# Query tiles zero-padded to both heads of a pair, so that scores use the whole array

## What was changed

qT gets a second copy: for head h the tile holds that head's 64 rows in `qT[:, h, :]` and zeros in the other head's 64 rows (written once, at the start). A score matmul then reads all 128 rows of kT and of `qT[:, h, :]`. The rotary addition for queries becomes two 64-row additions on GpSimd, each issued with a wait for GpSimd's previous instruction; the projection's copy in the neighbourhood branch becomes two 64-row copies on ScalarE. Keys are written as before. The weight ring has 8 slots in place of 10, which makes room for the larger qT.

```diff
--- before.py
+++ after.py
@@ -23,7 +23,7 @@
 OFF_GC = 7680
 OFF_ML = 8192
 EPS = 1e-6
-NW = 10
+NW = 8
 
 class Sched:
     def __init__(self, nc):
@@ -37,6 +37,7 @@
         self.waited = {e: {} for e in self.eng}
         self.state = {}
         self.dsem = {}
+        self.alone = False
 
     def _wait(self, e, tok):
         if tok is None:
@@ -87,8 +88,12 @@
                         d[k] = t
         self.state[new] = [None, d]
 
-    def op(self, e, fn, reads=(), writes=()):
+    def op(self, e, fn, reads=(), writes=(), alone=False):
         self.deps(e, reads, writes)
+        if e == "pool" and (alone or self.alone) and self.cnt[e]:
+            self._wait(e, ("s_pool", self.sem[e], self.cnt[e], "self"))
+        if e == "pool":
+            self.alone = alone
         ins = fn(self.eng[e])
         self.cnt[e] += 1
         ins.then_inc(self.sem[e], 1)
@@ -362,7 +367,10 @@
     vA_cms = [sb("vA", [128, 16, 256], BF16) for _ in range(2)]
     vAs = [c_.__enter__() for c_ in vA_cms]
     with ExitStack() as es_:
-        qTs = [es_.enter_context(sb("qT", [128, S], BF16)) for _ in range(2)]
+        qTs = [es_.enter_context(sb("qT", [128, 2, S], BF16)) for _ in range(2)]
+        for i, q_ in enumerate(qTs):
+            for h in range(2):
+                sch.op("dve", lambda e: e.memset(q_[64 - 64 * h:128 - 64 * h, h, :], 0.0), writes=[("qz", i, h)])
         kTs = [es_.enter_context(sb("kT", [128, S], BF16)) for _ in range(2)]
         multi = es_.enter_context(sb("multi", [128, 8 * 23 * 64], BF16))
         ropeC = multi[:, 0:4096].bitcast(F32)
@@ -489,8 +497,15 @@
                                                   stop=True), reads=[("qb", iq), "perm"], writes=[bkey(by)])
                 sch.op("dve", lambda e: e.tensor_tensor(out=t2[:, :], in0=banks[by][:, :], in1=ropeS[:, sl],
                                                         op=ALU.mult), reads=[bkey(by), ("ropeS", 0), ("ropeS", 1)], writes=[("t2", i2)])
-                sch.op("pool", lambda e: e.tensor_tensor(out=dst[:, sl], in0=t1[:, :], in1=t2[:, :], op=ALU.add),
-                       reads=[("t1", i1), ("t2", i2)], writes=[(dn, slot, tb)])
+                if which:
+                    sch.op("pool", lambda e: e.tensor_tensor(out=dst[:, sl], in0=t1[:, :], in1=t2[:, :], op=ALU.add),
+                           reads=[("t1", i1), ("t2", i2)], writes=[(dn, slot, tb)])
+                    return
+                for h in range(2):
+                    r_ = slice(64 * h, 64 * h + 64)
+                    sch.op("pool", lambda e: e.tensor_tensor(out=dst[r_, h, sl], in0=t1[r_, :], in1=t2[r_, :],
+                                                             op=ALU.add),
+                           reads=[("t1", i1), ("t2", i2)], writes=[(dn, slot, h, tb)], alone=True)
             return [c0, c1], late
 
         def fin_chunks(hf, jj, tb):
@@ -546,8 +561,14 @@
                 wv, wk = wq.get(idx[wname])
                 b = dbank()
                 mm_group(b, lambda c: wv[:, c, jj * 128:jj * 128 + 128], lambda c: hT[:, c, sl], 0, 8, [wk])
-                sch.op("act", lambda e: e.activation(out=dst[:, sl], in_=banks[b][:, :], func=AF.Copy),
-                       reads=[bkey(b)], writes=[(dn, jj, tb)])
+                if which:
+                    sch.op("act", lambda e: e.activation(out=dst[:, sl], in_=banks[b][:, :], func=AF.Copy),
+                           reads=[bkey(b)], writes=[(dn, jj, tb)])
+                else:
+                    for h in range(2):
+                        r_ = slice(64 * h, 64 * h + 64)
+                        sch.op("act", lambda e: e.activation(out=dst[r_, h, sl], in_=banks[b][r_, :], func=AF.Copy),
+                               reads=[bkey(b)], writes=[(dn, jj, h, tb)])
                 if jj == 1 and tb == 3:
                     wq.release(idx[wname])
             return f
@@ -726,18 +747,20 @@
                 p = ps[ip]
                 keys = set()
                 for (kt, q0, nq, scol, segs) in st:
-                    keys |= {("qT", slot, t) for t in tbs(q0, nq)} | {("kT", slot, t) for t in tbs(kt * 128, 128)}
+                    keys |= {("qT", slot, h, t) for h in range(2) for t in tbs(q0, nq)}
+                    keys |= {("kT", slot, t) for t in tbs(kt * 128, 128)}
 
                 def fs(pe):
                     for (kt, q0, nq, scol, segs) in st:
                         k0, qq = tok(kt * 128), tok(q0)
                         for h in range(2):
                             m = pe.matmul(banks[SB + h][:, scol:scol + nq],
-                                          lhsT=kT[h * 64:(h + 1) * 64, k0:k0 + dil * 127 + 1:dil],
-                                          rhs=qT[h * 64:(h + 1) * 64, qq:qq + dil * (nq - 1) + 1:dil],
+                                          lhsT=kT[:, k0:k0 + dil * 127 + 1:dil],
+                                          rhs=qT[:, h, qq:qq + dil * (nq - 1) + 1:dil],
                                           start=True, stop=True)
                     return m
-                sch.op("pe", fs, reads=sorted(keys), writes=[bkey(SB), bkey(SB + 1)])
+                sch.op("pe", fs, reads=sorted(keys) + [("qz", slot, 0), ("qz", slot, 1)],
+                       writes=[bkey(SB), bkey(SB + 1)])
                 lo = st[0][3]
                 hi = st[-1][3] + st[-1][2]
                 sv = psall[:, SB * 512:(SB + 2) * 512].rearrange("p (h x) -> p h x", h=2)[:, :, lo:hi]
@@ -1000,15 +1023,15 @@
                     ip = ring_next("p", NPB)
                     p = ps[ip]
                     ncol = st[-1][4] + 64 * st[-1][2]
-                    keys = [("qT", jj, b)] + sorted({("kT", jj, t // 4) for (t, _, _, _, _) in st})
+                    keys = [("qT", jj, 0, b), ("qT", jj, 1, b), ("qz", jj, 0), ("qz", jj, 1)] + sorted({("kT", jj, t // 4) for (t, _, _, _, _) in st})
 
                     def fs(pe):
                         for (t, u0, n, s0, off) in st:
                             q0 = 512 * b + 64 * u0
                             for h in range(2):
                                 m = pe.matmul(banks[SB + h][:, off:off + 64 * n],
-                                              lhsT=kT[h * 64:(h + 1) * 64, 128 * t:128 * t + 128],
-                                              rhs=qT[h * 64:(h + 1) * 64, q0:q0 + 64 * n], start=True, stop=True)
+                                              lhsT=kT[:, 128 * t:128 * t + 128],
+                                              rhs=qT[:, h, q0:q0 + 64 * n], start=True, stop=True)
                         return m
                     sch.op("pe", fs, reads=keys, writes=[bkey(SB), bkey(SB + 1)])
                     sv = psall[:, SB * 512:(SB + 2) * 512].rearrange("p (h x) -> p h x", h=2)[:, :, 0:ncol]
```

## The program it belongs to

```python
q = _rope_partial(_heads(parts[3 * g], DIL_HEADS), pos)      # (B, 8, S, 64)
k = _rope_partial(_heads(parts[3 * g + 1], DIL_HEADS), pos)
# banded: queries in blocks of 64, keys gathered with stride = dilation
s = jnp.einsum('nbqd,nbkd->nbqk', qb, kw) * (hd ** -0.5)
...
# neighbourhood branch, on the 32 x 64 token grid
sc = jnp.einsum('bhrqd,bhrjkd->bhrqjk', q5, k_rows) * (hd ** -0.5)
```

## Baseline

| | us |
|---|---|
| time, median of 3 runs | 1151.49 (1149.78 to 1152.03) |
| profiled execution | 1148.0 |
| its span, slowest core | 1146.5 |
| TensorE busy | 1010.7 (88%) |
| VectorE busy | 659.3 (58%) |
| ScalarE busy | 508.8 (44%) |
| GpSimd busy | 380.5 (33%) |
| TensorE busy, 125 to 160 us (dilation 1) | 33.8 of 35 |
| TensorE busy, 195 to 230 us (dilation 4) | 33.3 of 35 |
| TensorE busy, 265 to 300 and 300 to 335 us (dilation 16) | 30.4 and 29.5 of 35 |
| TensorE busy, 600 to 700 us (neighbourhood branch) | 92.2 of 100 |
| TensorE busy, 960 to 1100 us (merge stage) | 140.0 of 140 |
| TensorE waiting for a weight DMA, in all | 12.5, one wait |

### Its profile

One profiled execution on the slowest core, in us unless ns is written; L12 is line 12 of the kernel. 1 busy time (PEld: TensorE's weight loads), 2 busy tenths in 40 slices (PEclk: granted clock), 3 DMA queues, 4 the chain that ended last, 5 costly groups with the idle time before them and its releaser, 6 DMA issues.

```text
span 1146.5 us, 19234 instructions; the slowest of 8 cores (1141.4 to 1146.5 us)
## 1 busy us (share of the span) xinstructions
PE 1010.7 (88%) x6256; PEld 496.5 (43%) x6256; DVE 659.3 (58%) x821; ACT 508.8 (44%) x763; POOL 380.5 (33%) x334
## 2 busy tenths in 40 slices
PE   3479999999889999888989987877799999999995
PEld 2244655554455554643344433322244444444442
DVE  4376457568774678665668676767732222222276
ACT  4375654333346444434555654544332222222474
POOL 0146143345464434555331112111233434333200
PEclk9799999999999999988899998989899999999998
DMA  8799031120231302823111114200440406200187
GB/s 235 166 141 109 7 38 19 19 38 1 34 42 16 41 1 38 109 43 59 30 30 20 19 20 48 27 1 1 56 56 1 56 1 73 40 1 1 55 284 267
DMA packets 66080, 64.27 MB, mean 56 GB/s; under 512 B 2688, under 2 KB 59008, under 8 KB 65920
## 3 DMA queue, kind: packets, MB, share of 16 engines
q0 software_dynamic: 55200, 30.41, 22.1%
q1 hardware_dynamic: 10784, 32.64, 9.2%
HBM read 85.06 MB, written 8.39 MB: 82 GB/s over the span
## 4 chain that ended last, share of the span: by engine, by line
PE 71%; DVE 9%; DMA 8%; issue 6%; ACT 4%; POOL 2%; SPq 0%; DVEq 0%; ACTq 0%; POOLq 0%
PE psall L414 35%; PE psall L335 22%; PE psall L735 3%; PE psall L788 3%; PE psall L1033 3%; DMA xs<-x 3%; DVE t L985 3%; DMA accn<-x 2%; DMA rp<-rpbg 2%; PE psall L488 1%; DVE pA L1022 1%; PE psall L1009 1%; DMA ring<-w_in 1%; POOL multi L644 1%; DVE on L1216 1%
## 5 line engine op out<-in xcount | busy, mean ns | idle before, releaser
L414 PE MATMUL psall<-hT,ring 128*128 128x512 bf16 x1536 | 378.9, 391 | 17.4 <-DMA ring<-w_in 12.5
L414 PEld LDWEIGHTS psall<-hT,ring 128*128 128x128 bf16 x1536 | 143.3, 100 | 201.4 <-issue 62.5
L335 PE MATMUL psall<-hT,ring 128*128 128x512 bf16 x768 | 183.1, 382 | 3.9 <-DVE tF L980 2.7
L1157 DVE TENSOR_TENSOR tt<-psall,sg 128x512 f32<-128x512 f32 x96 | 66.2, 692 | 180.5 <-ACT sg L1146 173.2
L1146 ACT ACTIVATE sg<-psall,mb_sb 128x512 f32<-128x512 f32 x96 | 65.8, 688 | 176.1 <-PE psall L335 176.1
L414 PE MATMUL psall<-ring,hT 128*128 128x256 bf16 x1024 | 134.0, 281 | 7.5 <-ACT vA L436 4.8
L480 DVE TENSOR_TENSOR t<-psall,multi 128x512 f32<-128x512 f32 x96 | 66.1, 689 | 99.5 <-ACT multi L475 74.1
L414 PEld LDWEIGHTS psall<-ring,hT 128*128 128x128 bf16 x1024 | 107.3, 116 | 36.4 <-issue 18.2
L492 POOL TENSOR_TENSOR qT<-t,t 128x512 bf16<-128x512 f32 x48 | 65.1, 1356 | 157.7 <-DVE t L490 131.0
L335 PEld LDWEIGHTS psall<-hT,ring 128*128 128x128 bf16 x768 | 75.4, 98 | 96.2 <-issue 7.0
L985 DVE RECIPROCAL t<-t 128x256 f32<-128x256 f32 x64 | 109.7, 1734 | 1.3 <-ACT t L978 0.2
(11 more groups left out here) (103 smaller groups left out, 1217.3 us busy)
## 6 DMA issues: line engine op xcount, KB each, us to landing
ring<-w_in POOLq DMA_DIRECT2D x44, 512.0 KB, 7.5
xs<-x SPq DMA_DIRECT2D x16, 512.0 KB, 5.3
out<-on SPq DMA_DIRECT2D x16, 512.0 KB, 3.8
accn<-x SPq DMA_DIRECT2D x8, 512.0 KB, 12.2
accd<-x SPq DMA_DIRECT2D x8, 512.0 KB, 12.8
rp<-rpbg SPq DMA_DIRECT2D x16, 224.0 KB, 2.6
ring<-w_mem POOLq DMA_DIRECT2D x4, 512.0 KB, 5.7
ring<-w_out POOLq DMA_DIRECT2D x4, 512.0 KB, 18.2
```

The source lines that it names most:

```text
L335: m = pe.matmul(banks[bank_i][0:ncols, 0:n_], lhsT=wv[:, c, col0:col0 + ncols], rhs=r, start=(c == 0), stop=(c == nchunk - 1))
L414: m = pe.matmul(banks[bank][:, cols], lhsT=lhs_fn(c), rhs=rhs_fn(c), start=(c == 0), stop=(c == 7))
L1157: sch.op("dve", lambda e: e.tensor_tensor(out=tts[b][:, :], in0=banks[3 + b][:, :], in1=sgs[b][:, :], op=ALU.mult), reads=[bkey(3 + b), (" ...
```

## A guess before measuring

TensorE was taken to bound the stages where the change acts. Scores +28 us, two slots fewer +5 and doubled writes +1 gave a forecast of 1185 us, between 1167 and 1200, with slower at 0.93.

## Measured

New time over old: 1.043, so slower.

The changed kernel takes 1201.8 us (median of 10 runs), the kernel before 1150.78 us (10 runs); the ratio is 1.043, 95% interval 1.0414 to 1.0446. By the median the kernel is 51 us slower, 17 us more than forecast and just outside the range; by the ratio it is 49.5 us slower, which puts it on the edge of the range.

A forecast was written before the change was run, and what follows sets the result against it.

The forecast's parts named there:

- The two heads stream at the same time in the kernel before, and the change sets them one behind the other: Score matmuls on TensorE: a pair's two heads lose their simultaneous streams; at most about 0.1 us per step is saved.
- Each step grows by 0.3 us with dilation 4, 0.9 with 16, 0.1 with 1: Dilated windows, TensorE: +10 us over 32 steps of dilation 4, +14 over 16 of dilation 16, +3.5 over 32 of dilation 1.
- A fifth of this vanishes in idle stretches: Of about +36 us of added TensorE score work, a fifth vanishes, mostly in the dilation-16 windows, leaving +28 us.
- +8 us in the neighbourhood branch: Neighbourhood branch, 80 score steps: +0.2 us of stream less 0.1 us saved on each, about +8 us of TensorE.
- The score forecast as a whole, +28 us: Score matmuls in dilated windows and neighbourhood branch: about +36 us of TensorE, +28 us after idle stretches take a fifth.
- +5 us for two slots fewer: Merge stage: twice the third gate weight is requested about 6 us before use and lands after 7.5 us, +5 us.
- +1 us for the doubled writes: Doubled 64-row additions and copies lie on engines that are half idle: +1 us.
- The way to the other side that the prediction named: Gathered steps held by weight loads, tile switches above 0.1 us: whole-array form saves some, about 1147 us; faster given 0.04.

The follow-up runs named there:

- the third part: The kernel before with only the writing of the queries changed (doubled 64-row additions, each issued alone, and doubled copies): 1164.23 us, ratio 1.011.

## Afterwards

### Why the direction was right and the size wrong

The main cause. About half of the 51 us is the form of the score matmul in the dilated windows. Whole-array scores alone, in the kernel before, took 1176 us for 1150, and the windows grew by 26.0 us. Two 64-row matmuls in different halves of the array stream side by side; two whole-array ones stream one behind the other. That doubling is dear only where the stream is slow, and it is slow where queries are gathered. With neighbouring query columns and nothing else changed, the whole-array kernel took 1145.7 us; with neighbouring keys and gathered queries it stayed at 1178.2 us. Most of the other half is the merge stage with its two weight slots fewer: 18.9 us of the slowest core's 51, and 16.8 us when nothing but the slots was changed. The rest is 3.9 us in the neighbourhood branch and 3.6 us before the first window. The Trainium skill ("TensorEngine Tiling (Array Packing)", Key Properties) states that different tiles run matmuls in parallel; the trace agrees, with 0.39 us for two matmuls of 512 columns in two tiles and 0.59 to 0.60 us for two whole-array ones.

The step of the prediction that failed is the price of the two slots: +5 us, where the merge stage lost 18.9 us. These 14 us are most of the 17 us that the forecast lacked. The windows came out some 4 to 5 us above their share of it and the branch some 4 us below, which cancelled, and nothing had been put down for the 3.6 us before the first window. The prediction had a gate weight requested about 6 us ahead of its use and landing after 7.5 us. The request came only 2.8 us ahead, the landing took up to 11.6 us, and the half clock behind the wait was not in the sum.

Step by step, as the prediction put it:

- The two heads stream at the same time in the kernel before, and the change sets them one behind the other: right, by the figures just given.
- Each step grows by 0.3 us with dilation 4, 0.9 with 16, 0.1 with 1: right. Measured 0.80 for 0.49, 1.93 for 1.08, and 0.44 for 0.32 (dilation 1, from its steps in the two timelines). 32, 16 and 32 steps of these are 9.9 + 13.6 + 3.8 = 27.3 us, where the windows grew by 26.0 us with the scores alone.
- A fifth of this vanishes in idle stretches, mostly in the dilation-16 windows: wrong in place. In the windows 26.0 of 27.3 us arrived at the end, also in the dilation-16 ones, where TensorE was busy only 30 of 35 us. What vanished was the branch's part.
- +8 us in the neighbourhood branch: about right as added work, wrong as time. With whole-array scores alone TensorE was busy 5.9 us more there (251.9 for 246.0 us, means over eight cores), and the branch took 298.9 us for 299.2: all of it went into idle time, of which TensorE had 53 us. The saving was larger than one change of shape in some steps: where a score step follows a whole-array cross-attention matmul, the change takes away two, and from the score step before it to this one TensorE takes 4.76 us for 4.74; where the second score step follows a matmul on half of the columns, it takes 2.81 us for 2.71. The score forecast as a whole, +28 us, came out at +26 by luck, since the errors in the windows and in the branch cancelled.
- +5 us for two slots fewer: the mechanism was right, the size less than a third of what the slowest core lost (+18.9 us in the merge stage after the change, +16.8 us with the slots alone). The sum took the median landing of 7.5 us less 6 us of head start, twice. Three things were off. First, the head start: TensorE is done with the last of the three old gate weights 6.2 us before it is ready for the missing one (at 923.3 and 929.5 us on core 0), but GpSimd begins the request only behind its last addition for the tile, at 926.6 us, and 2.8 us are left, at the first of the two waits on all eight cores. With this alone the term would have been 4.7 us twice (an estimate from the median landing). Second, the landing varies between cores: the first wait was 3.0 to 3.1 us on three cores, where the weight landed 5.9 us after the request, and 4.3 to 8.8 us on the other five, where it took 7.1 to 11.6 us, and the metric is the slowest core. Three such loads are requested together and all cores do so at nearly the same time; that they crowd each other is argued from this, not shown. Third, after such waits TensorE ran at half clock (the lower of its two levels, 1.2 GHz): the granted clock was 0.81 in the 18 us around the 8.8 us wait, and the group of eight behind it took 3.46 us in place of 1.89. On core 0, 14.4 us of waits and 3.3 us of slow groups right behind them make 17.7 of the 18.9 us. One slot more in the merge stage alone took both waits away, brought the stage back to 251.4 us and took 11 us off the slowest core.
- +1 us for the doubled writes, since they lie on engines that are half idle: wrong as it stands, though little of it reached the changed kernel. With only the writes doubled the kernel took 1164.2 us, 13 us more. GpSimd had been busy 33% of the span, but it holds the t1 buffer of the rotary product while it adds, and in the dilation-16 windows of the second half, where it also finishes the first half's gates, VectorE waits for that buffer up to 3.0 us, PSUM banks come free later, and TensorE's granted clock fell behind the wait: 0.78 in 20 us where it had been 1.00 on one core, 0.91 on another. In the changed kernel the windows were no longer than with the scores alone (456.9 and 457.1 us, means over eight cores), so this part was hidden there. What is left of the term is the branch: 4.5 us more in the changed kernel and 2.9 us with the writes alone, by the same means, where the scores alone cost nothing. That ScalarE's two copies in place of one are the reason there was not tested apart.
- Nothing for the zeros: the stage before the first window grew by 2.9 us (mean over eight cores; 1.2 us with the doubled writes alone). VectorE spends 7.1 us on the zeros there. The zeros were not tested alone, and this stage differs by 4 us between the cores of one execution.

The prices of the three parts alone, 26, 14.5 and 13 us, add up to 53.5 us (61 us with the slots at their ratio of 1.019). That this is near the 51 us is in part luck: the windows' 7.5 us of the third part did not come on top of the first. The way to the other side that the prediction named, gathered steps held by their weight loads, is excluded by the run with neighbouring keys.

### What to carry to other kernels

Before two half-array matmuls are merged into whole-array ones, read the streaming rate of the moving operand from the distance between starts: doubling two matmuls of 512 columns costs 0.1 us where it is contiguous, and doubling a step of eight matmuls of 128 columns 0.85 us where it is gathered by 16. When buffers are taken away, count the most that a stage needs at once (nine here, eight left). Count the head start of a load from the moment at which its queue can issue it (2.8 us here, not 6), and price a missing buffer by the wait on the slowest core plus the half clock behind it, not by the median landing time. An engine that is busy a third of the time can still hold the buffer that the busy one waits for. Prices measured one by one need not add up: compare the stages as well as the totals.

### What the runs showed of the hardware that was not expected

- The stream of a matmul slows with the distance between its columns, even at a distance of 4 bf16 elements. Whole-array steps of dilation 4 (four matmuls of 192 or 256 columns) took 0.80 us gathered and 0.42 us with neighbouring columns; eight of 128 columns took 1.93 us at a distance of 16 and 0.56 us as neighbours, 241 against 70 ns each. The Trainium skill ("SBUF — State Buffer", Specifications (TRN2)) states that 16-byte lines give full bandwidth with at least two accesses to a line, and that each change to a new line costs something. At a distance of 4 bf16 elements two fall into each line, so by the first half of this that stream should be at full speed; here it took nearly twice as long, and the measurement decides.
- Gathered weights cost little: a step of eight matmuls took 1.93 us with gathered and 1.84 us with neighbouring keys, and the windows were equally long.
- An operation on 64 partitions takes as long as one on 128: GpSimd 1365 ns for 1356, ScalarE's copy of 512 columns 590 ns for 596.
- A change of tile shape costs about 0.1 us on TensorE. Two overlapping matmuls of 512 columns hold the queue for 0.32 us, of which one stream is 0.21. The same two cross-attention matmuls take 0.53 us to the start of the next score step where that step is in half-array shape, and 0.43 us where it is whole-array; first the kernel before, then whole-array scores alone:

```profile
570.65 0.59 PE L1068 MATMUL psall<-pA,twos 128*128 128x512 bf16 x2
571.18 0.39 PE L1009 MATMUL psall<-qT,kT 64*128 64x448 bf16 x4
```

```profile
595.22 0.59 PE L1068 MATMUL psall<-pA,twos 128*128 128x512 bf16 x2
595.65 0.60 PE L1009 MATMUL psall<-qT,kT 128*128 128x448 bf16 x4
```

The Trainium skill ("TensorEngine Tiling (Array Packing)", Key Properties) says that a change of tiling mode drains the engine; the 0.1 us agrees with it. It doesn't make the whole-array form the faster one: in the branch, where nothing is gathered, two matmuls of 512 columns took 0.44 us whole-array and 0.32 us in two halves.
